# Splitting the first gather of a mixture into two, the second half placed after four chunks of the gate product

### Which function is being tuned?

```python
def hier_moe(h, rg_w, rg_b, re_w, re_b, w_gate, w_up, w_down):
    # top-1 group, then the top-2 experts of that group; sorted dispatch
    ...
    xb = ht[row_tok].reshape(n_blocks, ROW_BLOCK, D)

    def expert_block(args):
        xr, e = args
        return (jax.nn.silu(xr @ w_gate[e]) * (xr @ w_up[e])) @ w_down[e]

    y = lax.map(expert_block, (xb, block_e)).reshape(n_rows, D).astype(jnp.float32)
    out = jnp.zeros((T, D), jnp.float32).at[row_tok].add(y * row_w[:, None])
    return out.astype(h.dtype).reshape(B, S, D)

for l in range(DEPTH):
    x = x + (pool_mixer if l < N_A else mla_attention)(...)
    x = x + hier_moe(rms_norm_2(x, ffn_norm[l]), ...)
```

### What was edited?

`gather_pe` takes the halves that it is to gather. For the first pair, TensorE gathers half 0, waits for its fill, issues the gate product's chunks 0 to 3, then gathers half 1, waits for its fill, and issues chunks 4 to 7. Every other gather is as before, and so is the order on the other engines.

```diff
-        def gather_pe(q):
-
-            for b in range(2):
+        def gather_pe(q, banks=(0, 1)):
+
+            for b in banks:
                 for c in range(4):
                     for t in range(NT):
                         last = nc.tensor.matmul(bank(GATHER[b])[:, c * P:(c + 1) * P], hs[:, t, (4 * b + c) * P:(4 * b + c + 1) * P], sel[:, t, :],
...
             q.first(pe, "sel", 1)
             pe.wait_ge(E("n_hs"), NT * (6 + l))
-            gather_pe(q)
-
             def gathered(b):
 
+                gather_pe(q, (b,))
                 q.first(pe, "xg", b + 1)
```

### What does the profiler show before the change?

How to read it: one execution, slowest core, us unless ns; L and a number is a source line. 1 busy time by engine, 2 the same in 40 slices (tenths; PEclk the granted TensorE clock), 3 DMA queues, 4 the chain that set the end, 5 groups by cost and what they waited for, 6 DMA issues and landing times.

```text
span 1792.3 us, 23432 instructions
## 1 busy us (share of the span) xinstructions
PE 1722.5 (96%) x9572; PEld 1133.6 (63%) x9572; DVE 860.0 (48%) x1512; ACT 488.2 (27%) x750; POOL 20.8 (1%) x31
## 2 busy tenths in 40 slices
PE   7998999999998999899999999989989999999997
PEld 6878999897788999744444444337674444444443
DVE  4667777674667777623233233232552332332323
ACT  4445444444445444310000000012431100010001
POOL 0100000000000000000000000000000000000000
PEclk9999999999999999999999999999989999999999
DMA  9524566565544556889999999996369999999995
GB/s 372 181 82 157 185 211 199 170 191 185 194 131 163 177 186 225 325 330 417 425 425 423 428 426 425 425 413 229 137 260 375 420 423 425 425 425 427 426 424 240
DMA packets 116617, 542.39 MB, mean 303 GB/s; under 512 B 5672, under 2 KB 51888, under 8 KB 88496
## 3 DMA queue, kind: packets, MB, share of 16 engines
q1 hardware_dynamic: 116096, 539.75, 76.4%
q10 hardware_dynamic: 432, 1.39, 0.2%
HBM read 540.07 MB, written 1.05 MB: 302 GB/s over the span
## 4 chain that ended last, share of the span: by engine, by line
PE 87%; DMA 4%; DVE 3%; ACT 2%; SPq 2%; issue 1%; POOL 0%; DVEq 0%; ACTq 0%; POOLq 0%
PE PS L1928 22%; PE PS L669 12%; PE PS L670 12%; PE PS L671 12%; PE PS L1958 11%; PE PS L1882 6%; DMA work<-w_up 4%; PE PS L516 2%; PE PS L1910 2%; SPq L2042 2%; PE PS L1911 1%; PE PS L1942 1%; ACT hs L415 1%; PE PS L1725 1%; PE PS L1426 0%
## 5 line engine op out<-in xcount | busy, mean ns | idle before, releaser
L1928 PE MATMUL PS<-ring,work 128*64 128x512 f32 x1152 | 279.3, 593 | 0.0
L2017 DVE SCALAR_TENSOR_TENSOR work<-PS,small,work 128x512 f32<-128x512 f32 x32 | 24.0, 751 | 404.5 <-PE PS L1928 404.5
L1928 PE MATMUL PS<-work 128*64 128x512 f32 x656 | 205.3, 595 | 0.0
L1928 PEld LDWEIGHTS PS<-ring,work 128*64 128x64 f32 x1152 | 91.1, 137 | 163.6 <-issue 163.4
L1958 PE MATMUL PS<-ring,work 128*64 128x512 f32 x576 | 160.2, 598 | 1.6 <-ACT work L1983 1.6
L1882 PEld LDWEIGHTS PS<-work,hs 128*128 128x128 f32 x1024 | 118.2, 194 | 27.5 <-issue 24.3
L1882 PE MATMUL PS<-work,hs 128*128 128x128 f32 x1024 | 124.3, 281 | 2.7 <-DVE work L1865 2.7
L1928 PEld LDWEIGHTS PS<-work 128*64 128x64 f32 x656 | 66.7, 138 | 92.0 <-issue 92.0
L1958 PE MATMUL PS<-work 128*64 128x512 f32 x368 | 124.3, 598 | 0.0
L1983 ACT ACTIVATE work<-PS 128x512 f32<-128x512 f32 x32 | 19.1, 598 | 334.5 <-PE PS L1942 334.5
L1143 DVE TENSOR_TENSOR r_w_lo<-ring,r_w_hi 128x1024 fp32r<-128x1024 f32 x64 | 78.2, 1225 | 66.0 <-ACT r_w_hi L1136 64.8
(11 more groups left out here) (344 smaller groups left out, 3422.1 us busy)
## 6 DMA issues: line engine op xcount, KB each, us to landing
ring<-w_gate SPq DMA_DIRECT2D x32, 2048.0 KB, 26.3
ring<-w_down SPq DMA_DIRECT2D x32, 2048.0 KB, 24.5
ring<-w_up SPq DMA_DIRECT2D x28, 2048.0 KB, 23.5
ring<-ffn_w_up SPq DMA_DIRECT2D x22, 2048.0 KB, 8.7
work<-w_gate SPq DMA_DIRECT2D x16, 2048.0 KB, 28.3
work<-w_down SPq DMA_DIRECT2D x14, 2048.0 KB, 20.3
work<-w_up SPq DMA_DIRECT2D x14, 2048.0 KB, 20.8
ring<-ffn_w_down SPq DMA_DIRECT2D x22, 1024.0 KB, 6.0
```

Of the source, the lines that this page charges most:

```text
L1928: last = nc.tensor.matmul(PS[CAP * e:CAP * (e + 1), what, :], xg[:, c, CAP * e:CAP * (e + 1)], chunk_of(w[e], c), start=(c == 0), stop=(c ...
```

### How fast was the old version?

| | |
|---|---|
| time, median of 3 runs | 1790.43 us (1785.67 to 1792.23) |
| the profiled execution, its own time | 1794.11 us |
| its span in the trace | 1792.3 us |
| TensorE busy (matmul) | 1722.5 us, 96% |
| VectorE busy | 860.0 us, 48% |
| ScalarE busy | 488.2 us, 27% |
| mean HBM rate over the span | 302 GB/s; about 425 GB/s inside the mixtures |
| chain that ended last | PE 87%, DMA 4%, DVE 3%, ACT 2% |
| longest wait of TensorE for a weight transfer in a mixture | 2.2 us in the first, 2.3 us in the second |

### What did the forecast say?

The prediction took TensorE to set the pace at the start of a mixture: 1.9 + 1.05 - 0.8 = 2.1 us later in each of two, 4.2 us in all, so 1794.5 us, 8 times in 10 between 1787.5 and 1800 us.

### Did it help?

New time over old: 1.003, so close to no change.

The changed kernel takes 1796.49 us (median of 15 runs, 1792.04 to 1804.17) against 1791.8 us of the kernel before (median of 15, 1785.67 to 1794.76): a ratio of 1.003, 95% interval 1.0017 to 1.0043, which is 5.4 us more (3.0 to 7.7). The profiled execution is among the quicker ones, 1792.85 us with a span of 1791.1 us, shorter than the span before: single executions scatter by more than the change costs, and largely with TensorE's mean granted clock, which was 0.988 in this execution and 0.984 in the profiled one of the kernel before. So the two traces are compared stage by stage, with every stage counted from the start of its first gather.

A forecast was written before the change was run, and what follows sets the result against it.

The forecast's parts named there:

- The terms of the delay: First pair's gate product: half a gather 1.9 us plus bare fill 1.05 us, less 0.8 us earlier start, ends 2.1 us later.
- The transfers give back the earlier start: Between 790 and 800 us transfers run at 371 GB/s against some 425, waiting for TensorE, so they don't keep their 0.8 us.
- How the delay reaches the end: Second refill, up product and all that follows on TensorE come 2.1 us later, so each mixture ends about 2.1 us later.
- The way to the other side: If transfers alone set a mixture's end, their 0.8 us earlier start comes off each of the two, giving 1788.8 us.
- a new pause in the second mixture: At the second mixture's gather, a pause could hold the clock low for four chunks: 3.5 us more, 1798 us with the sum.
- The size: Both mixtures together: about 2.1 us later in each, 4.2 us in all, 0.24%.

### Why was the prediction right?

The main cause of the 5.4 us (3.0 to 7.7) is the delay of the first pair, 2.13 and 2.30 us in the two mixtures of the trace, and transfers that rest that much longer, because TensorE empties its slots later. With idle products put behind the first four chunks of the kernel before, so that TensorE was 2.36 us later at that place without a pause, and nothing else changed, the same 5.4 us (3.4 to 7.4) were lost. The clock is not the cause: the mean granted clock of the changed kernel's 15 executions is 0.9854, that of 25 of the kernel before, timed along with the experiments, 0.9856.

- The terms of the delay. The prediction had 1.9 us for half a gather moved behind the first four chunks and 1.05 us for its bare fill, less 0.8 us for the earlier start: 2.1 us. The trace has a start 0.85 us earlier (2.91 against 3.76 us after the gather's start), the half gather with its fill at 2.84 us (763.07 to 765.91), and 0.14 us more for a product in two pieces (7.16 against 7.02 us): 2.13 us. In the second mixture it is 2.30 us.
- The transfers give back the earlier start. The prediction read a rate of 371 GB/s between 790 and 800 us as a gap in which the transfers wait for TensorE. That held: the first refill was issued 0.86 us earlier, and still 2.1 us' worth of bytes were missing 60 us after the gather's start. The rest after the first down product had deepened from 333 to 277 GB/s, and two more had appeared ahead of it.
- How the delay reaches the end. The prediction had it run on along TensorE as well as through the transfers. It runs through the transfers alone. The same idle products put into the sixth pair cost nothing (0.9984, 0.9973 to 0.9995): the transfers stayed full at 417 to 428 GB/s, and TensorE's wait for a weight in the fifteenth pair shrank from 2.2 to 0.2 us. Twice as many used up that wait and made the fifteenth pair 1.9 to 2.0 us late. So a delay of 2.3 us on TensorE is paid where the transfers wait for it, as in the first pair, and not where they are full, as in the sixth; the other pairs were not tried. On this step the prediction was lucky: along TensorE it would have charged the same 2.1 us for a delay anywhere in the mixture, and its number came out because the change acts in the first pair.
- The way to the other side was that transfers alone set the end of a mixture, so that the refill issued 0.8 us earlier saves 1.6 us in all. Its premise held and its conclusion did not: the later refills of the first pair came later, by 2.13 us for the second, and took back more than the first had gained. With the first refill at its old time and only what follows it delayed, the full loss was there.
- The prediction feared that a new pause in the second mixture could hold the clock low for four chunks, 3.5 us more. It did not: the first four chunks took 3.65 us there as in the first, at full clock, straight after the pause of 0.85 us. The gather itself was at the lower clock with and without the change.
- The size. 4.2 us were forecast. The fifteenth pair's up product starts 2.47 and 2.65 us later, 5.1 us in all. Of this, 4.4 us are the delay of the first pair, and 0.3 us in each mixture are transfers that took that much longer from there on. They took 0.2 to 0.5 us longer in every changed version in which TensorE still waits for the last weights, also where the idle products stand in the sixth pair and the first is untouched; whether that is an effect or the one profile of the kernel before was quick by 0.1% stays open. The interval of the measured cost (3.0 to 7.7) holds the forecast as well as the 5.1. In the second mixture of the trace, the product behind the wait also took 1.7 us longer, at a fallen clock; the equal mean clocks above show no sign that the change makes that more frequent.

### What carries over to other kernels?

A delay on the compute engine is worth what the slower party loses by it. Where transfers set the pace behind a deep pool of slots, look for the stretches in which they rest for want of an empty slot: here 2.4 us of compute in the first pair cost about that much in each mixture, while 2.3 us in the sixth pair cost nothing. And a half that is moved behind its first use takes the cover off the handoff between two engines: two bare handoffs, gather to fill to product, made the first pair 2.13 us late, one of them 1.27 us, and the earlier first refill gave nothing of it back.

### What did the runs show of the hardware?

In the kernel before, a wait of 2.2 us was followed by a fall of TensorE's clock, though it had run without a gap for over 300 us. Windows over the fifteenth pair's up product: of the kernel before, first and second mixture,

```profile
1156.09:1164.88 8.79, 8.79 (x33) 3.20 (x33) 0.00 (x0) 0.00 (x0) 0.00 (x0) 0.81 1.01 431
1733.73:1740.82 7.09, 7.09 (x33) 2.69 (x33) 0.00 (x0) 0.00 (x0) 0.00 (x0) 1.00 1.01 430
```

of the changed kernel, second mixture,

```profile
1730.78:1739.56 8.78, 8.78 (x33) 3.21 (x33) 0.00 (x0) 0.00 (x0) 0.00 (x0) 0.81 1.01 431
```

and of the kernel before with idle products of 2.28 us put into the sixth pair, first mixture, with a wait of 0.2 us ahead of it:

```profile
1158.95:1166.04 7.09, 7.08 (x33) 2.68 (x33) 0.00 (x0) 0.52 (x1) 0.00 (x0) 1.00 1.02 432
```

The mean granted clock is 0.81 behind the wait, and the product takes 8.78 instead of 7.09 us, 1.7 us more; its first matmuls take up to 1.06 us instead of 0.59, as at 1.2 GHz, and then it is back at 2.4 GHz. It happened behind seven of the eight waits of 2.2 to 2.7 us ahead of the fifteenth pair's up product in the profiles of this case (the product then took 8.70 to 8.78 us), and behind neither of the waits of 0.2 and 0.4 us there. The Trainium skill, "TensorE: Matmul & The Clock Gate", section "HAM oscillation — how this bites in real kernels", states that in its kernel waits of some 3 to 5 us for a transfer throttle TensorE so that the next tile starts at the lower clock; seven of eight waits here did the same, and they were shorter than those. This is how idle work put into slack can gain time: with those products in the sixth pair neither mixture shows a fall. At 1.7 us each that is up to 3.4 us, less the 0.7 us by which the fifteenth pair came later; 2.9 us (0.9 to 4.8) were gained. The mean granted clocks of all executions fit: 0.9876 over the 12 with the idle products in the sixth pair, 0.9856 over the 25 of the kernel before. By the rows above a fall takes 0.19 of the clock for 8.79 of 1790 us, 0.0009 of the mean (an estimate), so the difference is that of about two falls for each execution, one for each mixture. How often the clock fell at this place in executions without a profile is not on record.

The transfers' full rate inside a mixture is 416 to 432 GB/s in the windows shown that hold no rest. The Trainium skill, "Perfetto Trace Analysis", section "Roofline", gives about 435 GB/s for the sixteen DMA engines of one core; the windows agree.
